# Five norms of a two-block transformer kernel, computed by halves of the tokens across the tile in front and the two tiles behind

**Profiler page.** The page is one execution under the profiler, slowest core; times in us unless marked ns, Lnnn a source line. Parts: engine busy times, 40 slices in busy tenths (PEclk is TensorE's granted clock), DMA queues, the critical chain, the costliest instruction groups (busy, mean ns, idle before and its releaser), DMA issues.

```text
span 2849.2 us, 40632 instructions
## 1 busy us (share of the span) xinstructions
PE 2765.3 (97%) x16147; PEld 2227.0 (78%) x16147; DVE 1431.8 (50%) x2063; ACT 980.4 (34%) x1532; POOL 241.9 (8%) x318
## 2 busy tenths in 40 slices
PE   8999899999999999999999999999999999999998
PEld 6755787887887878888878888788887866788887
DVE  5787544667776555555433332433324876433322
ACT  4455443233332232222332222322223365422222
POOL 1001110111000111001110000000002300100000
PEclk9999999999999999999999999999999999999999
DMA  5421002763333646566223333333333310233332
GB/s 191 148 84 43 3 10 72 222 223 99 96 97 107 202 148 198 185 195 197 93 63 98 97 91 95 89 96 96 93 99 101 100 38 23 82 96 96 94 95 71
DMA packets 89844, 307.91 MB, mean 108 GB/s; under 512 B 11632, under 2 KB 12400, under 8 KB 89584
## 3 DMA queue, kind: packets, MB, share of 16 engines
q1 hardware_dynamic: 66928, 229.46, 26.5%
q0 software_dynamic: 22784, 76.56, 8.9%
HBM read 302.83 MB, written 2.10 MB: 107 GB/s over the span
## 4 chain that ended last, share of the span: by engine, by line
PE 91%; DVE 4%; ACT 3%; issue 1%; POOL 1%; DMA 0%; SPq 0%; DVEq 0%; ACTq 0%; POOLq 0%
PE psum L1931 24%; PE psum L1932 24%; PE psum L1933 24%; PE psum L2108 1%; PE psum L2110 1%; PE psum L2109 1%; PE psum L2619 1%; PE psum L2608 1%; PE psum L2006 1%; PE psum L2003 1%; PE psum L2002 1%; PE psum L2280 1%; PE psum L2310 1%; PE psum L2399 1%; PE psum L2327 1%
## 5 line engine op out<-in xcount | busy, mean ns | idle before, releaser
L1148 DVE TENSOR_TENSOR w_lo<-stage,w_hi 128x1024 fp32r<-128x1024 f32 (+2 forms) x441 | 518.4, 1176 | 825.9 <-ACT w_hi L656 825.8
L656 ACT ACTIVATE w_hi<-stage 128x1024 fp32r<-128x1024 f32 (+2 forms) x441 | 449.7, 1020 | 1203.6 <-PE psum L1933 1169.3
L1931 PE MATMUL psum<-h_hi,w_hi 128*128 128x512 f32 (+1 forms) x2024 | 791.2, 391 | 4.6 <-DVE w_lo L1148 3.7
L1932 PE MATMUL psum<-h_lo,w_hi 128*128 128x512 f32 (+1 forms) x2024 | 789.4, 390 | 0.0
L1933 PE MATMUL psum<-h_hi,w_lo 128*128 128x512 f32 (+1 forms) x2024 | 789.2, 390 | 0.0
L1931 PEld LDWEIGHTS psum<-h_hi,w_hi 128*128 128x128 f32 (+1 forms) x2024 | 380.3, 188 | 88.5 <-DVE w_lo L1148 6.0
L1933 PEld LDWEIGHTS psum<-h_hi,w_lo 128*128 128x128 f32 (+1 forms) x2024 | 380.3, 188 | 80.3
L1932 PEld LDWEIGHTS psum<-h_lo,w_hi 128*128 128x128 f32 (+1 forms) x2024 | 380.5, 188 | 78.9
L1931 PE MATMUL psum<-hid_hi,w_hi 128*128 128x512 f32 x880 | 343.7, 391 | 6.5 <-DVE hid L1238 6.5
L1933 PE MATMUL psum<-hid_hi,w_lo 128*128 128x512 f32 x880 | 343.1, 390 | 0.0
L1932 PE MATMUL psum<-hid_lo,w_hi 128*128 128x512 f32 x880 | 343.0, 390 | 0.0
(11 more groups left out here) (439 smaller groups left out, 2985.1 us busy)
## 6 DMA issues: line engine op xcount, KB each, us to landing
stage<-in_up SPq DMA_DIRECT2D x220, 512.0 KB, 3.6
mod_w<-in_mod_w POOLq DMA_DIRECT2D x144, 512.0 KB, 4.3
stage<-in_down SPq DMA_DIRECT2D x80, 448.0 KB, 3.4
stage<-in_down SPq DMA_DIRECT2D x40, 512.0 KB, 3.6
stage<-in_w_in SPq DMA_DIRECT2D x24, 512.0 KB, 3.7
stage<-in_w_qkv SPq DMA_DIRECT2D x24, 512.0 KB, 3.6
stage<-in_w_merge SPq DMA_DIRECT2D x16, 512.0 KB, 4.6
stage<-in_w_out SPq DMA_DIRECT2D x8, 512.0 KB, 4.5
```

The costliest lines, as they stand in the source:

```text
L656: act.activation(w_hi[:, c % 2, 0:kt * cols], stage[:, c % NSTAGE, 0:kt * cols], ACT.Copy).then_inc(hi_done, 1)
L1148: dve.tensor_tensor(w_lo[:, c % 2, 0:kt * cols], stage[:, c % NSTAGE, 0:kt * cols], w_hi[:, c % 2, 0:kt * cols].bitcast(F32), ALU.subtract ...
L1931: pe.matmul(dst, wh[:, n], a_hi[:, k], start=start and n == 0, stop=False)
L1932: pe.matmul(dst, wh[:, n], a_lo[:, k], start=False, stop=False)
```

**Timings so far.**

| | us |
|---|---|
| median of 3 runs | 2849.98 |
| lowest, highest | 2849.27, 2853.29 |
| profiled execution, its own time | 2850.95 |
| its span (first to last instruction) | 2849.2 |
| TensorE busy | 2765.3 (97%) |
| VectorE, ScalarE, GpSimd busy | 1431.8, 980.4, 241.9 |
| mean granted TensorE clock | 0.99 of full speed |

**Reference program.**

```python
def rms_norm(x, g):
    xf = x.astype(jnp.float32)
    y = xf * lax.rsqrt(jnp.mean(xf * xf, axis=-1, keepdims=True) + EPS)
    return (y * g.astype(jnp.float32)).astype(x.dtype)

def modulate(h, shift, scale):
    return h * (1 + scale) + shift

def swiglu(h, w_gu, w_down):
    g, u = jnp.split(h @ w_gu, 2, axis=-1)
    return (jax.nn.silu(g) * u) @ w_down
    ...
    h = modulate(rms_norm(x, norm_g[i, 0]), sh0, sc0)
    x = x + 0.5 * g0 * swiglu(h, ffn_w_gu[i, 0], ffn_w_down[i, 0])
```

**Modification.** At norms 1, 2, 5, 6 and 7 (`HALVED`) the 512 tokens are taken as two halves of 256 columns, e = 0 and 1.

- TensorE computes the last output tile by halves, into two banks: for `down`, both halves of its first unit, the first half of the second and third, then the second half of these. Between the pieces of the second half it issues the sum of the gathered squares, the sum of the first half's last square, and the first half's spread. `keep_busy` is left out at these norms.
- VectorE adds, ScalarE squares and roots, VectorE inverts each half by itself; then all eight tiles of half 0 are normalised, rounded and subtracted, then those of half 1. Half 1's addition stands behind the second tile of half 0, its square behind the second rounding, its root (and the dummy Silu, except at norm 6) behind the fourth, its reciprocal behind the sixth tile.
- `first_units` becomes `first_halves`: both units over half 0, then over half 1; half 1's sum stands in front of tile 2, its spread in front of tile 6.
- The two first units behind these norms are split early, into tiles of `hid_hi` and `hid_lo` that are free by then, and no longer wait for the two units in front of them.
- `mod_vectors(0)` moves into `down0` behind tile 6, `mod_vectors(1)` in front of `down2`.

```diff
+HALVED = [1, 2, 5, 6, 7]
...
+        EARLY = {seg[name].first + e: e for name in ("up0", "up1", "up3", "qkv", "up4") for e in range(2)}
...
+                if isinstance(i, int) and c in EARLY:
+                    act.wait_ge(unit_done, EARLY_FREE[c - EARLY[c]])
+                elif isinstance(i, int) and c - 2 in EARLY:
+                    act.wait_ge(unit_done, c - 3)
...
+            def round_halves(n_norm, shift):
+
+                square_half(n_norm, 0)
+                root_half(n_norm, 0)
+                for k in range(KD):
+                    round_half(n_norm, 0, k, shift)
+                    if k == 1:
+                        square_half(n_norm, 1)
+                    if k == 3:
+                        root_half(n_norm, 1)
+                        if n_norm in (1, 2, 5, 7):
+                            warm(ACT.Silu)
+                for k in range(KD):
+                    round_half(n_norm, 1, k, shift)
...
+            def norm_halves(n_norm, scale, shift, name, gate):
+
+                add_half(name, 0, gate, n_norm)
+                rec_half(n_norm, 0)
+                for e in range(2):
+                    dve.wait_ge(rbc_done, parts_before(n_norm) + e + 1)
+                    for k in range(KD + 1):
+                        if k < KD:
+                            norm_half(n_norm, e, k, scale)
+                        if k % 2:
+                            low_half(n_norm, e, k - 1, shift)
+                        if e == 0 and k == 1:
+                            add_half(name, 1, gate, n_norm)
+                        if e == 0 and k == 5:
+                            rec_half(n_norm, 1)
...
             def mixed_out(name, gate, tiles=range(KD)):
                 s = seg[name]
                 for n in tiles:
+                    lo(s.first + n + 2)
                     if n < KD - 1:
-                        lo(s.first + n + 2)
                         if s.name in MOD_AT:
                             mod(MOD_AT[s.name] + n)
-                    add_to_x(s, n, s.first + n, gate)
-                    if n == KD - 1:
-                        lo(s.first + n + 2)
+                        add_to_x(s, n, s.first + n, gate)
...
+            def first_halves(s, n_norm):
+
+                for e in range(2):
+                    for k in range(KD + LAG):
+                        if e == 0 and k == 2:
+                            sum_half(n_norm, 1)
+                        if e == 0 and k == 6:
+                            spread_half(n_norm, 1)
+                        for u, at in ((0, k), (1, k - LAG)):
...
+                            if u == 0:
+                                pe.wait_ge(hhi_done, at_part(n_norm, e, k))
+                            (wh, wl), dst = split_tiles(c), bank(s.tile + u)[:, side(e)]
+                            x_hi, x_lo = h_hi[:, at, side(e)], h_lo[:, at, side(e)]
+                            pe.matmul(dst, wh[:, at], x_hi, start=at == 0, stop=False, skip_group_check=True)
+                            pe.matmul(dst, wl[:, at], x_hi, start=False, stop=False, skip_group_check=True)
+                            if u == 0:
+                                h_lo_ready(pe, n_norm, k, e)
+                            m = pe.matmul(dst, wh[:, at], x_lo, start=False, stop=at == KD - 1, skip_group_check=True)
...
+            def last_tile_down(s, n_norm):
+
+                acts, c, tile = (hid_hi, hid_lo), s.first + 3 * (KD - 1), s.tile + KD - 1
+                (ka, na), (kb, nb), (kc, nc_) = DOWN
+                pe.wait_ge(lo_done, c + 1)
+                product_half(c, 0, 0, na, ka, acts, tile, True, False)
+                product_half(c, 1, 0, na, ka, acts, tile, True, False).then_inc(unit_done, 1)
+                pe.wait_ge(lo_done, c + 2)
+                product_half(c + 1, 0, 0, nb, kb, acts, tile, False, False)
+                pe.wait_ge(lo_done, c + 3)
+                product_half(c + 2, 0, 0, nc_, kc, acts, tile, False, True).then_inc(half_done, 1)
+                sum_gathered(n_norm)
+                product_half(c + 1, 1, 0, nb, kb, acts, tile, False, False).then_inc(unit_done, 1)
+                sum_half(n_norm, 0)
+                product_half(c + 2, 1, 0, 4, kc, acts, tile, False, False)
+                spread_half(n_norm, 0)
+                product_half(c + 2, 1, 4, nc_, kc, acts, tile, False, True).then_inc(unit_done, 1)
...
             def mixed_out(name, n_norm, operands, acts):
...
+                product_half(c, 0, 0, KD, 0, acts, tile, True, True).then_inc(half_done, 1)
+                sum_gathered(n_norm)
+                product_half(c, 1, 0, 5, 0, acts, tile, True, False)
+                sum_half(n_norm, 0)
+                product_half(c, 1, 5, KD, 0, acts, tile, False, True).then_inc(unit_done, 1)
+                spread_half(n_norm, 0)
```

More of the change, by code:

```diff
@@ L1028, in shift @@
                     return lambda k: modv[:, layer, 24 * which + k:24 * which + k + 1]
-                root(2)
-                if not first_block:
-                    hi(1)
                 act.wait_ge(mod_vec, 1)
-                round_h(2, shift(0, 0))
+                round_halves(2, shift(0, 0))
                 up(1)
@@ L1125, in _ @@
                 mixed_out("attn_out", 7)
-                root(7)
-                round_h(7, shift(1, 2))
+                round_halves(7, shift(1, 2))
                 up(4)
@@ L1743, in _ @@
                 mixed_out("mix_out", one)
-                norm(1, plain("norm_ffn"), zero_shift)
+                norm_halves(1, plain("norm_ffn"), zero_shift, "mix_out", one)
                 up(0)
@@ L1766, in _ @@
                 dve.wait_ge(mod_vec, 1)
-                norm(2, scale(0, 0), shift(0, 0))
+                norm_halves(2, scale(0, 0), shift(0, 0), "down0", one)
                 up(1)
@@ L1785, in _ @@
                 up(2)
-                down(2, gate(0, 2))
                 if first_block:
                     mod_vectors(1)
+                down(2, gate(0, 2))
                 dve.wait_ge(mod_vec, 2)
-                norm(5, scale(1, 0), shift(1, 0))
+                norm_halves(5, scale(1, 0), shift(1, 0), "down2", gate(0, 2))
                 up(3)
                 down(3, gate(1, 0))
-                norm(6, scale(1, 1), shift(1, 1))
+                norm_halves(6, scale(1, 1), shift(1, 1), "down3", gate(1, 0))
                 s = seg["qkv"]
@@ L1905, in _ @@
                 mixed_out("attn_out", gate(1, 1))
-                norm(7, scale(1, 2), shift(1, 2))
+                norm_halves(7, scale(1, 2), shift(1, 2), "attn_out", gate(1, 1))
                 up(4)
@@ L1934, in product, with product_half, sum_half, spread_half @@
                 m.then_inc(unit_done, 1)
+            def product_half(c, e, first, last, k0, acts, tile, start, stop):
+                wh, wl = split_tiles(c)
+                a_hi, a_lo = acts
+                dst = side_bank(tile, e)
+                for n in range(first, last):
+                    x_hi, x_lo = a_hi[:, k0 + n, side(e)], a_lo[:, k0 + n, side(e)]
+                    pe.matmul(dst, wh[:, n], x_hi, start=start and n == 0, stop=False, skip_group_check=True)
+                    pe.matmul(dst, wh[:, n], x_lo, start=False, stop=False, skip_group_check=True)
+                    m = pe.matmul(dst, wl[:, n], x_hi, start=False, stop=stop and n == last - 1, skip_group_check=True)
+                return m
+            def sum_half(n_norm, e):
+                pe.wait_ge(*((sq_done, KD * NORM[n_norm] + KD) if e else (sq_half, HALVED.index(n_norm) + 1)))
+                for tt in (2 * e, 2 * e + 1):
+                    m = pe.matmul(psum[:, 4, tt:tt + 1], sq(n_norm, KD - 1)[:, tt * P:(tt + 1) * P], means[:, 0:1],
+                                  start=False, stop=True, skip_group_check=True)
+                m.then_inc(ssq_done, 1)
+            def spread_half(n_norm, e):
+                pe.wait_ge(rstd_done, parts_before(n_norm) + e + 1)
+                for tt in (2 * e, 2 * e + 1):
+                    m = pe.matmul(spread_bank(e)[:, tt * P:(tt + 1) * P], rstd[:, tt:tt + 1].to_broadcast([P, P]), ident,
+                                  start=True, stop=True)
+                m.then_inc(rbc_done, 1)
+            def sum_gathered(n_norm):
+                pe.wait_ge(acc_done, adds_before(n_norm) + ADDS)
+                for tt in range(TT):
+                    pe.matmul(psum[:, 4, tt:tt + 1], sq_sum[:, tt * P:(tt + 1) * P], means[:, 0:1], start=tt == 0, stop=False,
+                              skip_group_check=True)
             def keep_busy(count):
@@ L2513, in _ @@
             if second_block:
-                spread_rstd(2)
                 up(1, 2)
@@ L2551, in pool_units @@
                     last.then_inc(pool_y, 1)
-                mixed_out("pool", 4, pool_units)
+                for n in range(KD):
+                    if n >= 4:
+                        pe.wait_ge(x_ready, KD * NORM[4] + n - 3)
+                    pool_units(n)
+                sum_squares(4, KD - 1)
```

165 lines of the change are left out of this document (118 added, 47 removed).

**Outcome.** Change in run time: +0.2%.

The changed kernel takes 2858.11 us (median of 16 runs, 2853.48 to 2860.86), the kernel before 2851.73 beside it (16 runs): the ratio is 1.002 with a 95% interval of 1.0013 to 1.0027, so the change costs 6.4 us, by the interval 3.7 to 7.7. The forecast was 2.8 us slower. The profiled execution after took 2857.90 with a span of 2856.0, 6.8 over the span before.

The account below looks back on a forecast made before the run. TensorE, busy 97% of the span, was taken as the bound. Terms for norms 2, 5, 6, 7, 1 and the clock, -0.35 - 0.35 - 1.0 + 0.9 + 1.9 + 1.7, gave 2.8 us slower: 2852.8, range 2842.5 to 2862 (own range 2847 to 2857).

Parts of the forecast that it names:

- rival (a): TensorE's clock falls at more norms than norm 1, 1.7 us each; 2859.6 at all four further norms; chance 0.20.
- The likeliest case: Whole kernel: time stays within about 0.2%, 5.7 us, of the kernel before; chance 0.53.
- The forecast case: Whole kernel: 2.8 us slower, 2852.8 on the median's scale; chance 0.50.
- Splitting on TensorE: Last and first tiles at the five norms: half matmuls every 0.120 us, 13.5 ns more per split, up to 6.5 us.
- Halved steps: VectorE, ScalarE, GpSimd: normalise 0.48, round 0.51, copy 0.42, VectorE's subtraction 0.48, GpSimd 0.68; a pair of tiles 1.48 us.
- (b): Rival: half steps on the engines are dearer; 0.05 more each gives 2858.8, full price some 35 us; chance 0.10.
- (c): Rival: halves cost half, TensorE sets the pace, gain stops at about 7, 2844 without norm 1's clock fall; chance 0.17.
- (d): Rival: first half's addition comes late, so the norm runs behind the last tile as before; about 2850; chance 0.03.
- Norms 2, 5, 6: Stretches from last tile to next product's third unit: gains of 0.35, 0.35 and 1.0 us.
- Table load: ScalarE's activation table load, free before, stands between fourth and fifth rounding; 1.40 us with its activation, none at norm 6.
- Norm 1's wait: TensorE stands 2.8 us in the last tile for GpSimd's sum; stretch 27.2 against 25.33, 1.9 lost.
- the clock: Behind norm 1's wait the clock falls to 0.50 for 3.41 us; half added, 1.7 us, bounds 0 and 3.4.

Follow-up runs that it names:

- e9: The changed kernel plus dummy products on TensorE, cut to the measured length of its waits at the five norms; 2852.93 us, ratio 1.0001 to the kernel before.
- e5: The changed kernel with tile 6 added first before norms 1 and 7, and the table load moved behind the third up weight's high part; 2846.73 us, ratio 0.9983.
- e8: The kernel before the change, with TensorE's dummy products left out at norms 1, 2, 5, 6 and 7; 2856.34 us, ratio 1.0012.
- e1: The changed kernel with tile 6 added, and its squares summed, earlier in front of norms 1 and 7; 2852.19 us, ratio 0.9997.

**Why the prediction was right, and where it was off.**

The direction held: 6.4 us slower, where 2.8 was forecast. The time lies in the stated range, but that range had been widened to take in the middle of rival (a), and it was needed: the forecast's own range ended at 2857. Of the 5.3 us between 2852.8 and 2858.11, 1.75 is the kernel before, 2849.98 from 3 runs and 2851.73 from 16. The likeliest case, within 0.2% (0.53), was missed narrowly, since 6.4 is over the 5.7 that the prediction named. The forecast case came true with part of rival (a). Point by point, the stretches without falls being those of e9:

- *Splitting on TensorE*: 0.12 a half matmul, as taken.
- *Halved steps*: normalise 0.48, round 0.51, copy 0.42, subtraction 0.48, as taken; GpSimd 0.73 to 0.74 where 0.68 was taken. A pair of tiles takes 1.46 at norm 5 in the trace after, 1.48 forecast. Rivals (b) and (c) fall with that, and (d) with the first up matmul 17.89 behind the start of the last tile, where it was 21.44.
- *Norms 2, 5, 6*: 0.6, 0.55 and 1.2 gained without the falls, forecast 0.35, 0.35 and 1.0. The gain of the front part is indeed given back in the chain. Behind the load the forecast named a wait for the fifth rounding of 0.7 to 1.0 at norms 1, 2, 5 and 7; it was 0.51 at norms 1 and 5, and at norms 2 and 7, where the clock had fallen, TensorE did not wait there.
- *Table load*: named as the step that was free before; e5 prices it at 1.4 at norm 5, the 1.40 of the forecast.
- *Norm 1's wait*: 2.8 forecast, 2.79 found. Without falls the stretch is 26.90, forecast 27.2. Norm 7: a wait of 0.6 forecast and 0.62 found; 26.1 without the fall, 26.0 forecast.
- *The step that failed is the clock.* The forecast added 1.7 at norm 1 alone, half of one fall of 3.41 us, with bounds of 0 and 3.4. It was 4.5, over the upper bound: the clock stayed at 0.50 for 6.8 us, came back, and fell again for 3.4. Half of the time at 0.50 was a fair price (4.5 of 10.2 us, with TensorE busy in nearly all of it); what the forecast had wrong is the length, one fall of 3.4 us where 10.2 came. Rival (a), at 1.7 a norm, had 0.20; the profile has it at two of the four further norms, at 1.0 each. In sum 6.5 us of clock where 1.7 was put, and 0.25 for all the rest where 1.1 was put, so that the two errors partly cancel. The reason against (a) was a stretch with a busy share of 0.64 at full clock; one such stretch proved no rule, since at norms 2 and 5 the same sequence fell in one place and not in the other. Nor were the stands as many as (a) says, a dozen in the first half: at norm 5 the trace names five waits over 0.15 us, of 0.17 to 0.51, in both halves together. Why the falls come at some norms and not at others stays open.

The Trainium skill's page "TensorE: Matmul & The Clock Gate", section "A second HAM failure mode: psum-queue depth-cycling", on which rival (a) was hung, has the clock swing where TensorE idles briefly between groups of matmuls. The runs agree: the clock swings at three of the five norms in the change and at all five in e8, and at none of them in e9, which fills the idles.

**What to carry to other kernels.**

When a change removes dummy work or makes many short waits on TensorE, put the clock down as a term of its own at every such place, and test it by filling the waits to their measured length: in the profiles that one experiment (e9) separated 6.5 us of clock from 0.25 us of everything else. When work is moved up to meet a reader earlier, look at what stands in front of its inputs on the other engines: the weight split and the mod product had made a late reader wait for 0.81 us (the kernel before, norm 1) and made an early one wait for 2.79. A table load that was free in a wait should be moved with care; its free place here was behind the last rounding and the next weight's high part, not between two roundings.

**What was not expected of the hardware.**

- A fall need not follow a long stand. At norm 2 of the change TensorE was busy 5.82 of the 6.40 us ahead of the fall, and the two waits there that the trace names, for GpSimd's low parts, are of 0.31 us each:

```profile
1029.00:1035.40 6.40, 5.82 (x41) 4.93 (x40) 3.91 (x10) 3.97 (x10) 1.34 (x2) 1.00 0.02 6
```

- The same order of instructions falls at one norm and not at another (norm 2, not 5, in the change; 5, not 2, in e1), so one profile tells only that falls happen; the mean clocks of all runs tell how often.
- A clock of 0.50 need not cost half of its time. At norm 1 of the change TensorE was busy 10.17 of the 10.2 us at 0.50, and they cost 4.5; the 6.8 us at norm 2 cost 1.05. There TensorE stood still for 0.79 us of the stretch, where in the same execution, with the same order and no fall, it stood 1.77 at norm 5: a slower TensorE waits less for the other engines, and that took up part of the loss.
